# One merge buffer filled during the attention stream, the last head written into it, and an output projection that begins on 512 rows

## The diff under test

One buffer `OA` holds all nine row tiles. It is filled inside the stream: group D and the gains when the last request begins (unit 77), the first three heads of A and C behind them, group B's values and two weight blocks at the last request's end (unit 86). VectorE writes the last head straight into `OA`, so it is no longer stored to DRAM and read back. ScalarE takes 25 sums of squares in units 84 to 92, three to a unit, and GpSimd normalizes group D during the stream. Behind the barrier only the last head's squares, the requests' rows and the powers remain, then scaling by one operation per group and tile. TensorE transposes six tiles, begins the projection's first 512 columns of two blocks once four tiles are split, and transposes the last three tiles between those products. The second barrier is gone; the load of x, whose memory `OA` takes, now waits for all nine transposes.

```diff
+        lo = Layout(arena, kp_at + NPG * GW, ARENA_W)
+        YB = lo.take(2 * ROWS, c=2, n=ROWS)
+        WFO = [lo.take(KD * P, k=KD, n=P) for _ in range(2)]
+        SQG = lo.take(2 * QT * HD, g=2, t=QT, d=HD)
+        S16 = lo.take(2 * QT, g=2, t=QT)
...
+        lo = Layout(arena, base - KD * ROWS, base - KD * ROWS + NPG * 512)
+        OA = lo.take((QT + 1) * 3 * GW, t=QT + 1, g=3, n=GW)
+        OAQ = lo.take(GW)
+        S3 = lo.take(3 * (QT + 1), g=3, t=QT + 1)
+        GNB = lo.take(3 * GW, g=3, n=GW)
...
+        SUMMED = [(2, t) for t in range(QT + 1)] + [(g, t) for t in range(QT) for g in range(2)]
+        SUM_FROM, SUM_EACH = LAST - 2, 3
...
+                def out_weights(n):
+                    return w("w_out")[:, :, bass.ds(n * P, P)].rearrange("o (k p) n -> p (o k) n", p=P)
+                def merge_in():
+                    sp.dma_start(OA[:, 0:QT, 2, :], o_s[0:SEQ, 3].rearrange("(t p) h d -> p t (h d)", p=P)).then_inc(S["od_in"], 16)
+                    sp.dma_start(OA[0:NS, QT, 2, :], o_s[SEQ:ROWS, 3].rearrange("r h d -> r (h d)")).then_inc(S["od_in"], 16)
+                    for n, g in enumerate((0, 2, 3)):
+                        spread(GNB[:, n, :], w("gnorm_g")[:, g, :], "gn_in")
+                    sp.wait_ge(S["o_out"], 16 * 9 * (NH - 1))
+                    for g in range(2):
+                        sp.dma_start(OA[:, 0:QT, g, 0:(NH - 1) * HD],
+                                     o_s[0:SEQ, 2 * g, 0:NH - 1].rearrange("(t p) h d -> p t (h d)", p=P)).then_inc(S["oh_in"], 16)
...
+                    if u == FIRST + EVERY * (NB - 1):
+                        merge_in()
...
                         sp.wait_ge(S["pt_T"], done(("pv", NB - 1)))
                         sp.dma_start(OCB[0:32], oc_s.rearrange("b r d -> r b d")).then_inc(S["ocb_in"], 16)
+                        sp.dma_start(YB, y_s.rearrange("p (c n) -> p c n", c=2)).then_inc(S["yb_in"], 16)
+                        for k in range(2):
+                            sp.dma_start(WFO[k], out_weights(k)).then_inc(S["wo_in"], 16)
                 for g, x in enumerate((OH, OC)):
                     sp.wait_ge(S["oc_ready"], g + 1)
                     sp.dma_start(of_s[g], x[0:32]).then_inc(S["os_out"], 16)
-                sp.wait_ge(S["o_ready"], NH)
-                head_out(NH - 1)
-                sp.wait_ge(S["o_out"], 16 * 9 * NH)
                 sp.wait_ge(S["os_out"], 32)
+                for b in range(NB):
+                    for g in range(2):
+                        sp.dma_start(OA[b * NT:(b + 1) * NT, QT, g, :].rearrange("p (h d) -> p h d", h=NH),
+                            of_s[g, :, b, :].rearrange("(h t) d -> t h d", h=NH)).then_inc(requests_in, 16)
+                sp.wait_ge(S["od_in"], 32)
+                sp.wait_ge(S["oh_in"], 32)
+                sp.wait_ge(S["gn_in"], 48)
+                sp.wait_ge(S["yb_in"], 16)
+                sp.wait_ge(S["wo_in"], 32)
                 sp.wait_ge(S["old_out"], 32)
                 arrive(sp, "sp")
                 if stop <= 6:
...
-                over_tiles(sp, oa_in, between={1: gains_in, 5: first_weights})
+                    sp.dma_start(WFO[k], out_weights(n)).then_inc(S[f"w_in{k}"], 16)
+                out_block(2, 0)
+                out_block(3, 1)
+                sp.wait_ge(S["oa_T"], QT + 1)
                 sp.dma_start(XT.rearrange("p k n -> p (k n)"), x_s).then_inc(S["x_in"], 16)
-                with sp.Fori(0, KD // 2 - 1) as i:
+                with sp.Fori(0, KD // 2 - 2) as i:
                     for k in range(2):
-                        out_block(2 * i + 2 + k, k)
+                        out_block(2 * i + 4 + k, k)
...
-                    r = rows_of(t)
+                def oa_T(t):
+                    k, r = t % 2, rows_of(t)
                     pe.wait_ge(S["oa_ready"], t + 1)
-                    if not (isinstance(t, int) and t < 2):
+                    if t >= 2:
                         pe.wait_ge(S["oa_ev"], t - 1)
...
-                with pe.Fori(0, KD // 2) as i:
+                def out_columns(n, a, wd, meanwhile=None):
+                    for c in range(KD):
+                        if meanwhile and c in meanwhile:
+                            oa_T(meanwhile[c])
+                        for m, (ww, xx) in enumerate(((WH, OTH), (WH, OTL), (WL, OTH))):
+                            last = mm(PS[:, 1536 * n + a:1536 * n + a + wd], ww[n][:, c, :], xx[:, c, a:a + wd],
+                                      start=c == 0 and m == 0, stop=c == KD - 1 and m == 2)
+                    return last
+                for t in range(6):
+                    oa_T(t)
+                for n in range(2):
+                    pe.wait_ge(S["w_lo"], n + 3)
+                    if n == 0:
+                        pe.wait_ge(S["oa_ev"], QT // 2)
+                    out_columns(n, STARTS[0], WIDTHS[0], {3: 6, 6: 7} if n == 0 else {1: 8})
+                pe.wait_ge(S["oa_ev"], QT + 1)
+                for n in range(2):
+                    for a, wd in zip(STARTS[1:], WIDTHS[1:]):
+                        last = out_columns(n, a, wd)
+                    last.then_inc(S["g_mm"], 1)
+                with pe.Fori(0, KD // 2 - 1) as i:
                     for k in range(2):
-                        n = 2 * i + k
+                        n = 2 * i + 2 + k
...
+                def group_sum(x):
+                    n, (g, t) = SUMMED.index(x), x
+                    r, width = rows_of(t), GW if g == 2 else (NH - 1) * HD
+                    if n == 0:
+                        act.wait_ge(S["od_in"], 32)
+                    elif g < 2:
+                        act.wait_ge(S["oh_in"], 32)
+                    if n:
+                        act.wait_ge(S["ss_ready"], n)
+                    run(OAQ[0:r, 0:width], OA[0:r, t, g, 0:width], ACT.Square, scale=GW ** -0.5,
+                        accum_out=S3[0:r, g, t:t + 1]).then_inc(S["ss_ready"], 1)
...
+                    if u >= SUM_FROM:
+                        for x in SUMMED[SUM_EACH * (u - SUM_FROM):SUM_EACH * (u - SUM_FROM + 1)]:
+                            group_sum(x)
...
+                run(SQG.rearrange("p g t d -> p t g d"), OA[:, 0:QT, 0:2, (NH - 1) * HD:], ACT.Square, scale=GW ** -0.5).then_inc(S["h3_sq"], 1)
+                run(OTH[:, 2:4, :], YB, ACT.Copy).then_inc(S["y_hi"], 1)
+                for k in range(2):
+                    split_weights(k, KD, k, None, WFO)
+                act.wait_ge(requests_in, 256 * l + 256)
+                for g in range(2):
+                    if g:
+                        act.wait_ge(S["ss_ready"], g)
+                    run(OAQ[0:NS, :], OA[0:NS, QT, g, :], ACT.Square, scale=GW ** -0.5,
+                        accum_out=S3[0:NS, g, QT:QT + 1]).then_inc(S["ss_ready"], 1)
...
+                for t in range(QT + 1):
+                    r, at = rows_of(t), (4 + 2 * (t % 2)) * 512
                     act.wait_ge(S["oa_T"], t + 1)
...
+                    if h == NH - 1:
+                        for x in range(v, v + 8):
+                            if x % 3 == 0:
+                                V.tensor_scalar(OA[:, QT - 1 - x // 3, 0, (NH - 1) * HD:], bank(6 + n % 2)[:, (x - v) * HD:(x - v + 1) * HD],
+                                                ri[:, x - v:x - v + 1], None, ALU.mult)
...
                     dve.wait_ge(S["dve_done"], chain.next())
-                    V.tensor_tensor(ON, ON, ou[:, :, 2, :], ALU.add).then_inc(S["o_ready"], 1)
+                    out = ON if h < NH - 1 else OA[:, 0:QT, 1, (NH - 1) * HD:]
...
+                def group_norm(t):
                     r = rows_of(t)
...
-                    V.tensor_tensor(OA[k][0:r], OA[k][0:r], GNB[0:r], ALU.mult).then_inc(S["oa_ready"], 1)
-
-                dve.wait_ge(S["y_in"], 64)
-                group_norm(0, 0)
-
...
+                dve.wait_ge(S["h3_sq"], 1)
+                norm_step(V.reduce_sum(S16, SQG, AX))
+                V.scalar_tensor_tensor(S16, S16, EPS, S3[:, 0:2, 0:QT], ALU.add, ALU.add).then_inc(S["row_mean"], 1)
+                dve.wait_ge(S["y_hi"], 1)
+                V.tensor_tensor(OTL[:, 2:4, :], YB, OTH[:, 2:4, :], ALU.subtract)
+                group_norm(0)
+                group_norm(1)
+                for k in range(2):
+                    low_weights(k, KD, k, WFO)
+                dve.wait_ge(S["ss_ready"], 2)
+                V.tensor_scalar(S3[0:NS, 0:2, QT], S3[0:NS, 0:2, QT], EPS, None, ALU.add).then_inc(S["row_mean"], 1)
+                for t in range(QT + 1):
+                    if t + 2 <= QT:
+                        group_norm(t + 2)
+                    low(t)
...
+                def od_step(op, n):
+                    op.then_inc(S["od_norm"], 1)
+                    pool.wait_ge(S["od_norm"], n)
+                pool.wait_ge(S["ss_ready"], QT + 1)
+                pool.wait_ge(S["gn_in"], 48)
```

(106 more changed lines are left out.)

## What the kernel has to compute

```python
def merge_and_ffn(x, outs, p):
    o = jnp.concatenate([rmsnorm(o_i.reshape(B, T, GROUP_WIDTH), p['gnorm_g'][i])
                         for i, o_i in enumerate(outs)], axis=-1)
    h = x + o @ p['w_out']
    u = jax.nn.relu(rmsnorm(h, p['norm2_g']) @ p['w_ff1'])
    return h + jnp.square(u) @ p['w_ff2']
```

## The kernel as it stood

| what | value |
|---|---|
| median of the runs | 3958.62 us |
| the profiled execution's own time | 3954.27 us |
| its span | 3952.4 us |
| TensorE busy, share of the span | 3397.9 us, 86% |
| first layer, stretch from 960 us to 990 us: TensorE / ScalarE / VectorE busy, clock | 26.83 / 12.66 / 11.18 us, 1.00 |
| from 1050 us to 1100 us: TensorE / ScalarE / VectorE / GpSimd busy, clock | 12.32 / 20.21 / 25.34 / 6.84 us, 0.50 |
| from 1100 us to 1206 us: TensorE / ScalarE / VectorE busy, clock | 90.16 / 11.18 / 23.00 us, 0.93 |

### Profiler output for the unedited kernel

How to read it: one execution, slowest core, us unless ns; L and a number is a source line. 1 busy time by engine, 2 the same in 40 slices (tenths; PEclk the granted TensorE clock), 3 DMA queues, 4 the chain that set the end, 5 groups by cost and what they waited for, 6 DMA issues and landing times.

```text
span 3952.4 us, 56316 instructions
## 1 busy us (share of the span) xinstructions
PE 3397.9 (86%) x22402; PEld 1935.9 (49%) x22618; DVE 1444.0 (37%) x2734; ACT 1009.9 (26%) x1785; POOL 187.3 (5%) x132
## 2 busy tenths in 40 slices
PE   6989968889577999899989896888883889999998
PEld 3445446666333444444445453566662444444444
DVE  1576643333423321232127755433344233113311
ACT  2112324444313210121011131334442132102201
POOL 0211100000000000000002111000000000000000
PEclk8999979999788999999989898899996999999999
DMA  6322242232221120111062234233303012102211
GB/s 195 107 84 87 98 121 104 82 129 76 62 83 37 46 63 25 44 52 54 19 197 76 71 100 131 55 127 117 121 26 123 21 48 58 53 11 58 69 42 45
DMA packets 376528, 308.24 MB, mean 78 GB/s; under 512 B 129198, under 2 KB 362315, under 8 KB 368971
## 3 DMA queue, kind: packets, MB, share of 16 engines
q1 hardware_dynamic: 368922, 204.67, 18.2%
q0 software_dynamic: 7424, 101.19, 6.9%
HBM read 263.82 MB, written 47.05 MB: 79 GB/s over the span
## 4 chain that ended last, share of the span: by engine, by line
PE 75%; DVE 9%; issue 4%; ACT 4%; SPq 3%; DMA 3%; POOL 1%; POOLq 0%; DVEq 0%; ACTq 0%
PE PS L893 40%; PE PS L998 8%; PE PS L1253 4%; PE PS L1272 4%; PE PS L911 3%; DVE arena L1799 3%; PE PS L1149 2%; PE PS L885 2%; PE PS L1286 1%; PE PS L975 1%; PE PS L1195 1%; DVE arena L2052 1%; ACT arena L1522 1%; POOL arena L2410 1%; PE PS L1156 1%
## 5 line engine op out<-in xcount | busy, mean ns | idle before, releaser
L893 PE MATMUL PS<-arena 128*128 128x512 bf16 (+1 forms) x10152 | 1599.3, 318 | 85.7 <-DVE arena L1740 41.6
L893 PEld LDWEIGHTS PS<-arena 128*128 128x128 bf16 x10368 | 780.1, 98 | 904.2 <-issue 89.2
L998 PE MATMUL PS<-arena 128*128 128x512 f32 (+3 forms) x1152 | 484.1, 576 | 0.9 <-ACT arena L1419 0.9
L1395 ACT ACTIVATE arena<-arena 128x1024 bf16<-128x1024 f32 (+1 forms) x112 | 145.5, 1301 | 1245.9 <-PE PS L893 1133.9
L2318 DVE TENSOR_TENSOR arena<-PS,arena 128x1088 f32 (+1 forms) x48 | 62.0, 1292 | 763.7 <-PE PS L893 763.7
L998 PEld LDWEIGHTS PS<-arena 128*128 128x128 f32 (+1 forms) x1152 | 210.9, 187 | 241.9 <-issue 207.5
L2057 DVE TENSOR_REDUCE arena<-PS 128x1 f32<-128x1024 f32 (+5 forms) x192 | 138.7, 723 | 366.7 <-PE PS L1256 366.5
L1253 PE MATMUL PS<-arena 128*128 128x512 f32 (+3 forms) x576 | 234.1, 514 | 18.0 <-ACT arena L1531 16.8
L2351 DVE SCALAR_TENSOR_TENSOR arena<-PS,arena 128x1088 f32<-128x1088 f32 x64 | 82.6, 1291 | 382.2 <-PE PS L893 382.2
L1272 PE MATMUL PS<-arena 128*128 128x64 f32 x1632 | 217.1, 279 | 0.0
L1272 PEld LDWEIGHTS PS<-arena 128*128 128x128 f32 x1632 | 204.7, 198 | 8.3 <-issue 5.0
(11 more groups left out here) (319 smaller groups left out, 2861.9 us busy)
## 6 DMA issues: line engine op xcount, KB each, us to landing
arena<-in_w_ff SPq DMA_DIRECT2D x64, 512.0 KB, 4.0
arena<-in_w_ff SPq DMA_DIRECT2D x32, 1024.0 KB, 5.5
arena<-in_cache_nsa_kv SPq DMA_DIRECT2D x256, 64.0 KB
x_s<-arena SPq DMA_DIRECT2D x2, 4352.0 KB, 20.0
arena<-x_s SPq DMA_DIRECT2D x2, 4352.0 KB, 13.5
arena<-in_w_in SPq DMA_DIRECT2D x4, 2048.0 KB, 11.4
arena<-in_w_out SPq DMA_DIRECT2D x16, 512.0 KB, 4.1
arena<-o_s SPq DMA_DIRECT2D x48, 128.0 KB, 2.4
```

Source lines behind the costliest of these rows:

```text
L893: last = mm(PS[:, 1536 * k + a:1536 * k + a + wd], ww[:, c, :], xx[:, c, a:a + wd], start=c == 0 and n == 0, stop=c == blocks - 1 and n == 2)
L998: last = mm(PS[0:r, c * 512:c * 512 + b - a], XNT[:, j, t * P:t * P + r], Wt[:, j, a:b], start=j == 0, stop=j == KD - 1)
L1395: run(WH[k][:, 0:blocks, :], WF[k][:, 0:blocks, :], ACT.Copy).then_inc(S["w_hi"], 1)
```

## A guess before measuring

TensorE was taken as the limit outside the gap, where no engine is full. A gap 47 us shorter, less about 5, about 3 and 0 to 5 us, left about 37 us a layer, 74 in all: 3884 us, range 3866 to 3906.

## On the chip

The kernel now needs 2.5% less time.

The kernel takes 3854.92 us (median of four runs, 3852.99 to 3859.90) against 3958.55 us: a ratio of 0.9746, 95% interval 0.9729 to 0.9763, or 103.6 us less. The profiled execution took 3859.90 us with a span of 3858.1 us, 94.3 us less than the span before.

What follows compares the result with a forecast made beforehand.

Steps and rivals of the forecast that it cites:

- The term for the gap: Between attention's last matmul and the output projection's first: falls from 74.5 to about 27 us, 47 us less a layer.
- the barrier 7 us after attention's last matmul: Start of the gap: the barrier comes about 7 us after attention's last matmul, as sixteen small loads still follow on the queue.
- From there to the first product: Behind the barrier: last head's squares, a power, group B, weights and six tiles; first product about 20 us later.
- the pace of 1.8 us a tile: Six tiles through scaling, transpose and split behind the barrier: VectorE sets the pace at some 1.8 us a tile.
- The terms for what is given back: Three losses a layer: squares about 5 us, transposes about 3 us, load of x 0 to 5 us.
- Three transposes between the products: In the output projection: three transposes moved in between the products cost about 3 us a layer.
- The load of x: In the output projection: the 13.5 us load starts after the ninth transpose and may hold the third block 0 to 5 us.
- The end of the stream: Last nine units of attention's stream: squares on ScalarE delay its evictions and exponentials, about 5 us a layer.
- The 25 squares on ScalarE: Twenty-five squares of about 0.6 us within nine units of the stream: about 5 us of delay a layer.
- The strongest way to a slower kernel: Squares hold TensorE 16 us, x 13.5 us, tiles take 20 us more, transposes 3 us: 52.5 against 47 us, near 3970 us; slower: 0.02.

## Review

### Why the direction was right and the size too small

The prediction said 3884 us, in a range from 3866 to 3906 us; the kernel took 3854.92 us, 29 us less than the forecast and 11 us below the range. The direction and the main mechanism held; several sizes were off, nearly all to the same side.

**The main cause of the gain** is the stretch between attention's last matmul and the first product of the output projection, in which TensorE hardly works: it fell from 74.5 to 22.6 us in each of the two layers, 51.9 us. Taken apart by undoing: with loads, sums of squares and group D's scaling put back behind the barrier the stretch was 44.5 to 45.0 us (22 us more) and the time 3895.1 us; with the last head stored to DRAM and read back it was 31.7 to 32.3 us (9 to 10 us more) and the time 3874.4 us; without the early start on 512 rows it was 28.6 us (6 us more) and the time 3867.0 us. With all three undone it was 57.8 us and the time 3916.1 us. So 35 of the 52 us come from these three parts, the filling inside the stream first among them, and 17 us from the merge's new form, in which all loads, sums and powers are taken for all tiles at once instead of in a chain for each tile, and the second barrier is missing.

**The term for the gap was 5 us a layer too small.** The prediction took 47 us, for a gap of 27 us; 51.9 us were measured. It put the barrier 7 us after attention's last matmul, because sixteen small request loads had still to be issued. This path was wrong: the loads took 5.43 us together, began while the last matmuls ran and were all issued 2.5 us after their end, and the barrier waited for VectorE's last operation on the last head, which ended 3.2 us after theirs. So the barrier came after 4.3 us. From there to the first product it took 18.3 us where 20 us were estimated; the pace of 1.8 us a tile was right.

**The terms for what is given back were too large, 10 us a layer against 5.3 us measured.**

- Three transposes between the products were to cost 3 us. They took 1.8 us (0.66, 0.66 and 0.51 us), at a granted clock of 1.00, where a transpose of a 128-row tile takes 1.51 us in the gap, at 0.50. The whole projection is only 0.5 us longer, since before the change its first 2.7 us ran at 0.50, and now it starts at 1.00: an estimated 1.4 us, half of those 2.7, comes back.
- The load of x, which waits for the ninth transpose, was to hold the projection's third block for 0 to 5 us. It held it for nothing: x was issued at 1074.60 us, VectorE could add at 1087.96 us, and TensorE still had two blocks to finish, until 1090.8 us.
- The end of the stream, from the last request's value products to attention's last matmul, was to be 5 us longer and is 4.8 us longer, but for another reason, so this number was right by luck. The 25 squares on ScalarE, which were to delay TensorE, cost nothing: in the run without GpSimd's wide multiplications, but with all squares, TensorE kept step with the kernel before to 0.02 us up to the pause ahead of the clock's dip (16.33 against 16.34 us). What costs is GpSimd's multiplication of group D, behind which a small VectorE operation took 3.19 us instead of 0.28 us and TensorE waited 2.3 us (2.5 us of the stretch, read where the last head went through DRAM and the clock stayed at 1.00); three writes of the last head, which lengthened one wait from 1.00 to 1.57 us (0.6 us); and a granted clock that falls to 0.50 for some microseconds after a pause (1.7 us in the changed kernel).

Together the gap and these terms give 51.9 - 5.3 = 46.6 us a layer where 37 us were forecast: 93 us in all, 19 us of the 29 us that were missed.

**The rest, about 10 us, no term covered**, and it is not shown to be the change's. It is the distance of the profiled executions from their medians: the two traces differ by 94.3 us, close to the 93 us of the stages, but the execution profiled before lay 4.3 us below its median and the one after 5.0 us above. Other stages nearly cancel within the traces, and here the clock differs. In the one before, TensorE ran at half clock in the second ten microseconds of attention in both layers; in the one after it was at 0.94 to 0.95 of full speed by then, and the part of attention up to the last request's value products took 464.0 and 460.5 us instead of 465.8 and 466.5 us, 7.8 us in all, of which a start of the first layer's attention that was 5.1 us later takes back most. Six variants of the changed kernel, each with a part of it undone or left out, show both cases: of their twelve layers four were at half clock there and took 465.8 to 468.0 us, the others 458.8 to 462.2 us. Runs of the kernel before spread from 3945 to 3966 us. Whether the change makes the early rise of the clock more likely stays open.

**The strongest way to a slower kernel did not come about in any of its parts.** The squares were to hold TensorE for 16 us, x for 13.5 us, and the tiles were to pass at half the pace; the squares and x did not hold TensorE, and the tiles passed at the 1.8 us each that were assumed.

The Trainium skill, page "SBUF — State Buffer", section "SBUF: two separate sides", says that VectorE and GpSimd share a pair of ports under an exclusive lock, which an operation of VectorE with two inputs in SBUF needs as well when GpSimd reads there, and that the later one waits until the other is through. The trace agrees: the 24x128 operation that took 3.19 us ended at 2909.93 us, GpSimd's 128x2048 multiplication at 2909.79 us, and without the multiplication it took 0.28 us.

### What to carry to other kernels

A stage between two long matmul stages is read as one gap on TensorE: what is moved ahead of the barrier shortens it, here by 22 us a layer for loads, sums and group D's scaling, 20 us of which the whole time shows. It is cheap as long as the engine that takes it on does not hold up what TensorE waits for next: the squares on ScalarE cost nothing, GpSimd's multiplication 2.5 us. A chain of load, sum, power and scaling for each tile costs more than the same steps taken once for all tiles, 43.9 against 15.8 us from the first tile to the ninth, though the longer wait ahead of the first tile takes half of that back (39.6 against 25.1 us). Price transposes and loads that move in among products by the clock and the slack there, not by what they took in the gap.

### What was not expected of the hardware

- 4.63 us of ScalarE work in a 5 us window of the stream did not move TensorE at all; 4.53 us of GpSimd work did, through a VectorE operation of 0.28 us that became 3.19 us.
- Without GpSimd's wide multiplications, a pause of TensorE that was 0.58 us longer than before (1.58 against 1.00 us) was followed by a fall of its granted clock to 0.50, which cost about 3 us: four matmuls of 512 columns took 3.44 us instead of 1.94 us. With loads, sums and group D's scaling behind the barrier the same pause, 1.57 us, was followed by such a fall in the second layer (38.8 us for the stretch) and not in the first (35.6 us), so the pause alone does not decide it.
- The same part of attention took 462.2 us in the first layer and 465.8 us in the second of one execution, without the early start: in its second ten microseconds the granted clock was 0.93 in the first layer and 0.50 in the second.
